# A two-block transformer on eight cores: the scan of the first mixer in chunks of 128 tokens with a carried state

## What was changed

The scan is cut into four chunks of 128 tokens. Of the decays and of the products of B and C only the four diagonal blocks of 128x128 are made. B is transposed once per group (`btok`), x is scaled a second time by the decay to the end of its chunk (`XE`), and the product of the two gives a local state for each of the first three chunks (`state` on TensorE). VectorE carries the states from chunk to chunk, one operation per head and chunk (`state` on VectorE). The carried states are multiplied with C into a bank of their own (`yc`), and VectorE multiplies that by the decays from the start of the chunk (`EC`) and adds it to the output. The cumulated step sizes now start anew in each chunk. B and C have two buffers each. What is left out below are semaphore numbers, constants and the preparation of the step sizes.

```diff
@@ -193,7 +195,9 @@
         side = list(early)
         for x in now:
             due.remove(x)
-            side.append((2 if x[1][0] == "gscale" else 7, x[1]))
+            side.append(({"gscale": 2, "state": 3}.get(x[1][0], 7), x[1]))
+            if x[1][0] == "tok":
+                due.append((no + 1, ("state", x[1][1])))
             if x[1][0] == "gsum":
                 due.append((no + (5 if x[1][1] == 0 else 3), ("gscale", x[1][1])))
         mine = gates[:]
@@ -212,10 +216,8 @@
             due.append((no + 2 + (n == 20), ("tok", n - 16)))
         elif n >= 37:
             g = n - 36
-            due.append((no + 2, ("mix", g, 0)))
-            due.append((no + 2, ("mix", g, 1)))
-            due.append((no + 3, ("mix", g, 2)))
-            due.append((no + 4, ("mix", g, 3)))
+            due.append((no + 2, ("mix", g)))
+            due.append((no + 2, ("btok", g)))
 
     def zed(n):
         steps.append(("zed", n))
@@ -247,9 +249,9 @@
     steps.append(("dt", 2))
     tile(17)
     conv(36)
-    tile(18, [(7, ("prior",))])
-    tile(0, [(7, ("flip",))])
-    tile(1, [(1, ("mix", 0, 0)), (2, ("spread", 0)), (3, ("mix", 0, 1)), (5, ("mix", 0, 2)), (6, ("mix", 0, 3))])
+    tile(18, [(7, ("hilo",)), (7, ("flip",))])
+    tile(0, [(7, ("ends",))])
+    tile(1, [(1, ("mix", 0)), (2, ("spread", 0)), (4, ("btok", 0))])
     steps.append(("near", 0))
     conv(16)
     steps.append(("silu", 16))
@@ -261,7 +263,7 @@
     steps.append(("zsilu", 1))
     steps.append(("mul", 0))
     conv(17)
-    tile(2)
+    tile(2, [(4, ("state", 0))])
     zed(2)
     y(0)
     conv(18)
@@ -419,23 +421,26 @@
...
-    LL = [low(f"LL{i}", [128, 2, 1664], F32, ph2) for i in range(2)]
-    BC = low("BC", [128, 2, S], F32, ph2)
+    LL = [low(f"LL{i}", [128, 2, S], F32, ph2) for i in range(2)]
+    BC = low("BC", [128, 4, S], F32, ph2)
     tri = low("tri", [128, S], F32, ph2)
     pick = low("pick", [128, 32], F32R, ph2)
-    before = low("before", [128, 128], F32, ph2)
     U = [low(f"U{i}", [128, S + 3], F32, ph2) for i in range(2)]
     CV = [low(f"CV{i}", [128, S], F32, ph2) for i in range(2)]
     XD = low("XD", [128, 4, 4, 128], F32, ph2)
-    CB = [low(f"CB{i}", [128, 1280], F32, ph2) for i in range(2)]
+    CB = [low(f"CB{i}", [128, S], F32, ph2) for i in range(2)]
     CH = low("CH", [128, S], F32R, ph2)
     HQ = low("HQ", [128, 128], F32R, ph2)
     CM = low("CM", [128, 128], F32, ph2)
+    BT = [low(f"BT{i}", [128, 3 * 128], F32, ph2) for i in range(2)]
+    XE = [low(f"XE{i}", [128, 3, 128], F32, ph2) for i in range(2)]
+    ST = [low(f"ST{i}", [128, 3, 128], F32, ph2) for i in range(2)]
+    EC = [low(f"EC{i}", [128, 3 * 128], F32, ph2) for i in range(2)]
+    WE = low("WE", [128, 3, 32], F32, ph2)
+    AE = low("AE", [128, 2, 32], F32, ph2)
     DTT = low("DTT", [128, 4, 32], F32, ph2)
-    NCT = low("NCT", [128, 4, 32], F32, ph2)
     CMT = low("CMT", [128, 4, 32], F32, ph2)
     negA = low("negA", [128, 1], F32, ph2)
-    prior = low("prior", [128, 1], F32, ph2)
 
     DB = [low("DB1", [128, S], F32, ph2)]
     ph3 = ExitStack()
@@ -633,13 +636,16 @@
                     bk.place("sum x", 3, (s_sums, sums_no["x"]), (s_sv, taken["x"]))
                 elif side == "xscale":
                     bk.place("spread x", 3, (s_spread, spreads["x"] + 1), (s_rs, 1))
-                elif side == "prior":
-                    bk.place("prior", 3, (s_prior, 1), (s_pv, 1))
                 elif side == "flip":
-                    bk.place("flip", 3, (s_flip, 1), (s_nct, 1))
+                    bk.place("flip", 3, (s_dt_pe, DTP["flip"]), (s_dt_act, DTA["turned"]))
+                elif side == "ends":
+                    bk.place("ends", 3, (s_dt_pe, DTP["ends"]), (s_dt_act, DTA["end"]))
                 elif side == "mix":
-                    i = 4 * m[0] + m[1] + 1
-                    bk.place(("mix", m[0], m[1]), tring.next(), (s_mix, i), (s_cb, i))
+                    bk.place(("mix", m[0]), tring.next(), (s_mix, m[0] + 1), (s_cb, m[0] + 1))
+                elif side == "btok":
+                    bk.place(("btok", m[0]), tring.next(), (s_btok, m[0] + 1), (s_bt, m[0] + 1))
+                elif side == "state":
+                    bk.place(("local", m[0]), tring.next(), (s_local, m[0] + 1), (s_state, m[0] + 1))
                 elif side == "spread":
                     for h in (2 * m[0], 2 * m[0] + 1):
                         bk.place(("decay", h), cring.next(), (s_dec, h + 1), (s_ll, h + 1))
@@ -653,6 +659,7 @@
                     bk.place("spread " + s, tring.next(), (s_spread, spreads[s] + 1), (s_ynorm, 4 * m[0] + 4))
         elif what == "y":
             bk.place(("y", n), 6, (s_y, n + 1), (s_yn, n + 1))
+            bk.place(("yc", n), (4, 5)[n] if n < 2 else 3, (s_y, n + 1), (s_yn, n + 1))
     for n in range(4):
         bk.place(("oa", n), 4 + n, whole("ssm_out_a", 7), (s_res, n + 1))
     bk.place("spread g2", 2, (s_spread, spreads["g2"] + 1), (s_ynorm, 12))
@@ -898,24 +905,43 @@
...
+            elif what == "ends":
+
+                o = opened("ends")
+                w.wait_ge(s_dt_act, DTA["turned"])
+                e.matmul(o[:, 0:96], ident[:, 127:128].to_broadcast([128, 128]),
+                         CMT[:, 0:3, :].rearrange("p a b -> p (a b)"), start=True, stop=True).then_inc(s_dt_pe, 1)
             elif what == "mix":
-                g, k = m
-                n = S - 128 * k
-                o = opened(("mix", g, k))
+                g = m[0]
+                o = opened(("mix", g))
                 w.wait_ge(s_silu, max(conv_no[32 + g], conv_no[36 + g]) + 1)
-                e.matmul(o[:, 0:n], BC[:, 0, 128 * k:128 * k + 128], BC[:, 1, 128 * k:S], start=True,
-                         stop=True).then_inc(s_mix, 1)
+                for k in range(4):
+                    x = slice(128 * k, 128 * k + 128)
+                    f = e.matmul(o[:, x], BC[:, g % 2, x], BC[:, 2 + g % 2, x], start=True, stop=True)
+                f.then_inc(s_mix, 1)
+            elif what == "btok":
+                g = m[0]
+                o = opened(("btok", g))
+                w.wait_ge(s_silu, conv_no[32 + g] + 1)
+                for k in range(3):
+                    x = slice(128 * k, 128 * k + 128)
+                    f = e.transpose(o[:, x], BC[:, g % 2, x], ident[:, :])
+                f.then_inc(s_btok, 1)
+            elif what == "state":
+
+                q = m[0]
+                o = opened(("local", q))
+                w.wait_ge(s_bt, q // 4 + 1)
+                w.wait_ge(s_xd, q + 1)
+                for k in range(3):
+                    x = slice(128 * k, 128 * k + 128)
+                    f = e.matmul(o[:, x], BT[q // 4 % 2][:, x], XE[q % 2][:, k, :], start=True, stop=True)
+                f.then_inc(s_local, 1)
             elif what == "tok":
                 t = m[0]
                 o = opened(("tok", t))
@@ -961,9 +988,16 @@
             w.wait_ge(s_mul, q + 1)
             w.wait_ge(s_xd, q + 1)
             for k in range(4):
+                x = slice(128 * k, 128 * k + 128)
                 for p in range(2):
-                    m = e.matmul(y[64 * p:64 * p + 64, 128 * k:S], XD[:, k, j, 64 * p:64 * p + 64],
-                                 LL[q % 2][:, p, 512 * k:512 * k + S - 128 * k], start=k == 0, stop=k == 3)
+                    e.matmul(y[64 * p:64 * p + 64, x], XD[:, k, j, 64 * p:64 * p + 64], LL[q % 2][:, p, x], start=True,
+                             stop=True)
+            y = opened(("yc", q))
+            w.wait_ge(s_state, q + 1)
+            for k in range(3):
+                x = slice(128 * k, 128 * k + 128)
+                m = e.matmul(y[:, x], ST[q % 2][:, k, :], BC[:, 2 + q // 4 % 2, 128 * k + 128:128 * k + 256], start=True,
+                             stop=True)
             m.then_inc(s_y, 1)
 
         def first_mixer():
@@ -1374,20 +1411,29 @@
...
+            elif what == "ends":
+                w.wait_ge(*bk.full["ends"])
+                w.wait_ge(s_dt_dve, DTV["left"])
+                e.activation(AE[:, :, :].rearrange("p a b -> p (a b)"), PB[3][:, 32:96], ACT.Exp)
+                e.activation(WE[:, :, :], WE[:, :, :], ACT.Exp).then_inc(s_dt_act, 1)
+            elif what == "btok":
+                g = m[0]
+                w.wait_ge(*bk.full["btok", g])
+                if g >= 2:
+                    w.wait_ge(s_local, 4 * g - 4)
+                e.activation(BT[g % 2][:, :], PB[bk.bank["btok", g]][:, 0:384], ACT.Copy).then_inc(s_bt, 1)
 
         def decays(q):
             for h in (2 * q, 2 * q + 1):
@@ -1398,20 +1444,18 @@
                 else:
                     o = DB[h % 2]
                     w.wait_ge(s_db[h % 2], 16 * (q - 1))
-                w.wait_ge(s_nct, 1)
+                w.wait_ge(s_dt_act, DTA["turned"])
                 if q >= 2:
                     w.wait_ge(s_y, q - 1)
+                    w.wait_ge(s_yn, q - 1)
                 for k in range(4):
```

(127 more changed lines are left out.)

37 lines of the change are left out of this document (18 added, 19 removed).

## What the kernel has to compute

```python
def ssd_chunked_scan(xh, dt, A, Bm, Cm):   # h_t = exp(dt_t A) h_(t-1) + dt_t B_t x_t^T,  y_t = C_t h_t
    def step(state, inp):                  # one chunk of tokens; any chunk length gives the same y
        x_c, dt_c, B_c, C_c = inp
        cum = jnp.cumsum(dt_c * A_g, axis=1)
        L = jnp.exp(jnp.where(causal, cum[:, :, None] - cum[:, None, :], -jnp.inf))
        CB = jnp.einsum('btgn,bsgn->btsg', C_c, B_c)
        y_intra = jnp.einsum('btsg,btsgh,bsgh,bsghp->btghp', CB, L, dt_c, x_c)
        y_inter = jnp.einsum('btgn,bghpn,btgh->btghp', C_c, state, jnp.exp(cum))
        w_end = jnp.exp(cum[:, -1:] - cum) * dt_c
        new_state = state * jnp.exp(cum[:, -1])[..., None, None] + \
            jnp.einsum('bsgn,bsgh,bsghp->bghpn', B_c, w_end, x_c)
        return new_state, y_intra + y_inter
...
def mamba2_mixer(h, w_in, conv_w, conv_b, dt_bias, A_log, D_skip, g_out, w_out):
    z, xBC, dt_raw = jnp.split(h @ w_in, [D_INNER, D_INNER + CONV_DIM], axis=-1)
    xBC = jax.nn.silu(causal_depthwise_conv(xBC, conv_w, conv_b))
    ...
    y = ssd_chunked_scan(...) + D_skip[:, None] * xh
    y = y * jax.nn.silu(z)             # then a norm by group, and the product with w_out
```

## The kernel as it stood

| | before |
|---|---|
| median of 3 runs | 837.16 us |
| the profiled execution's own time | 835.94 us |
| span of its slowest core (core 5) | 834.2 us |
| spans of the eight cores | 830.1 to 834.2 us |
| mean granted TensorE clock by core | 0.973 to 0.994 |
| TensorE busy | 806.3 us (97%) |
| VectorE busy | 475.5 us (57%) |
| ScalarE busy | 340.7 us (41%) |

### Its profile

How to read it: one execution, slowest core, us unless ns; L and a number is a source line. 1 busy time by engine, 2 the same in 40 slices (tenths; PEclk the granted TensorE clock), 3 DMA queues, 4 the chain that set the end, 5 groups by cost and what they waited for, 6 DMA issues and landing times.

```text
span 834.2 us, 12017 instructions; the slowest of 8 cores (830.1 to 834.2 us)
## 1 busy us (share of the span) xinstructions
PE 806.3 (97%) x4669; PEld 589.2 (71%) x4669; DVE 475.5 (57%) x1008; ACT 340.7 (41%) x671; POOL 41.0 (5%) x112
## 2 busy tenths in 40 slices
PE   7999999999999999999999999999999999979986
PEld 6887777777777788888864658999999396323321
DVE  4979999999888675687876882422200143011001
ACT  5476988888787743423223444100011010000100
POOL 2000000301030030000010000000000000000000
PEclk8999999999999999999999999999999999998887
DMA  8341454445534223323999425999999999999994
GB/s 243 98 130 51 104 124 102 126 102 118 109 104 100 88 89 101 101 72 101 326 337 332 149 76 167 332 348 282 293 301 323 290 324 344 321 343 321 331 332 167
DMA packets 49336, 168.95 MB, mean 203 GB/s; under 512 B 5632, under 2 KB 6912, under 8 KB 49280
## 3 DMA queue, kind: packets, MB, share of 16 engines
q1 hardware_dynamic: 46032, 158.81, 59.2%
q0 software_dynamic: 2240, 7.34, 5.4%
q10 hardware_dynamic: 1008, 2.03, 0.8%
HBM read 167.83 MB, written 0.33 MB: 202 GB/s over the span
## 4 chain that ended last, share of the span: by engine, by line
PE 82%; DVE 7%; DMA 6%; ACT 3%; issue 2%; SPq 0%; DVEq 0%
PE pb L1021 14%; PE pb L854 12%; PE pb L855 11%; PE pb L856 11%; PE pb L1029 10%; PE pb L1211 5%; DMA wb<-in_ffn_out 5%; PE pb L965 4%; PE pb L1158 2%; PE pb L1228 2%; PE pb L1100 2%; PE pb L1080 2%; PE pb L1110 1%; DVE CV L1820 1%; DMA H<-in_x 1%
## 5 line engine op out<-in xcount | busy, mean ns | idle before, releaser
L854 PE MATMUL pb<-XR,wr 128*128 128x512 f32 x344 | 141.6, 412 | 0.0
L855 PE MATMUL pb<-XL,wr 128*128 128x512 f32 x344 | 135.1, 393 | 0.0
L856 PE MATMUL pb<-XR,wl 128*128 128x512 f32 x344 | 135.0, 392 | 0.0
L1648 DVE TENSOR_TENSOR wl<-raw,wr 128x1024 fp32r<-128x1024 f32 (+1 forms) x60 | 72.1, 1202 | 25.2 <-ACT wr L1345 25.1
L1345 ACT ACTIVATE wr<-raw 128x1024 fp32r<-128x1024 f32 (+1 forms) x60 | 62.3, 1038 | 58.2 <-PE pb L856 55.6
L854 PEld LDWEIGHTS pb<-XR,wr 128*128 128x128 f32 x344 | 65.1, 189 | 16.5 <-issue 3.6
L1021 PE MATMUL pb<-XW,wb 128*128 128x130 f32 (+1 forms) x640 | 74.1, 275 | 2.4 <-DVE SG L2036 1.6
L856 PEld LDWEIGHTS pb<-XR,wl 128*128 128x128 f32 x344 | 65.0, 189 | 14.4
L1021 PEld LDWEIGHTS pb<-XW,wb 128*128 128x128 f32 x640 | 72.7, 190 | 3.1 <-DVE SG L2036 2.0
L855 PEld LDWEIGHTS pb<-XL,wr 128*128 128x128 f32 x344 | 65.3, 190 | 12.7 <-issue 0.2
L1820 DVE SCALAR_TENSOR_TENSOR CV<-U,vec,CV 128x512 f32<-128x512 f32 x72 | 54.1, 752 | 2.6
(11 more groups left out here) (420 smaller groups left out, 1260.9 us busy)
## 6 DMA issues: line engine op xcount, KB each, us to landing
raw<-in_ssm_in SPq DMA_DIRECT2D x40, 512.0 KB, 3.8
wb<-in_mix_rows SPq DMA_DIRECT2D x26, 512.0 KB, 5.5
wb<-in_ffn_in SPq DMA_DIRECT2D x24, 512.0 KB, 12.4
wb<-in_ffn_out SPq DMA_DIRECT2D x17, 512.0 KB, 15.4
wb<-in_ffn_a SPq DMA_DIRECT2D x17, 512.0 KB, 18.5
DB<-cum POOLq DMA_DIRECT2D x28, 256.0 KB, 5.0
wb<-in_mla_in SPq DMA_DIRECT2D x11, 512.0 KB, 11.0
raw<-in_ssm_out_a SPq DMA_DIRECT2D x8, 512.0 KB, 3.7
```

Of the source, the lines that this page charges most:

```text
L854: e.matmul(o, r, xr, start=first, stop=False)
L855: e.matmul(o, r, xl, start=False, stop=False)
L856: return e.matmul(o, l, xr, start=False, stop=last)
L1648: e.tensor_tensor(wl[j % NS][:, 0:width(j)], raw[j % NR][:, 0:width(j)], wr[j % NS][:, 0:width(j)].bitcast(F32), ALU.subtract).then_inc(s_ ...
```

## Forecast, written ahead of the run

The prediction took the scan as bound by TensorE, never idle, with VectorE close to full and about 2% to give. 837 us plus 2 for TensorE's products and 10 for stalls made 849 us, 8 times in 10 between 834 and 868.

## Measured

New time over old: 1.0153, so slower.

| | before | after |
|---|---|---|
| median of 4 executions | 837.69 us | 850.21 us |
| ratio to before, 95% interval | | 1.0153 [1.0135, 1.0170] |
| own time of the profiled execution; spans of its eight cores | 835.94 us; 830.1 to 834.2 us | 850.44 us; 846.3 to 848.5 us |
| TensorE, VectorE, ScalarE busy on the slowest core (5 before, 7 after) | 806.3, 475.5, 340.7 us | 799.1, 484.0, 321.8 us |

A forecast was written before the change was run, and what follows sets the result against it.

The forecast's parts named there:

- the same (within 2%): Whole kernel: time within 2% of before, given 0.60; faster by over 2% had 0.03, slower by over 2% 0.37.
- TensorE's exchange of products: Scan, TensorE: 22 us of block products go, 23 to 29 us of states and products with C come; net -2 to +5 us.
- VectorE's work: Scan, VectorE: mask multiply falls from 48.4 to about 20 us, 46 us are added; net plus 8 to 13 us.
- ScalarE, forecast as -30 us: ScalarE loses some 30 us of work, which nobody waits for.
- Ten microseconds of stalls: Round trips between TensorE and VectorE: stalls of 1 to 3 us on early pairs, below 1 us on most others, 10 us in all.
- The strongest way to slower: VectorE falls behind, every round trip stalls TensorE by 1.5 us or more, 25 to 30 us over 16 pairs: 865 us.

## Looking back

### Why the prediction was right, and where steps of it missed

The prediction gave 849 us, between 834 and 868, with the same (within 2%) as the likeliest outcome. The kernel took 850.2 us against 837.7 us before, 1.0153 times as long [1.0135, 1.0170]. The main cause is TensorE standing still for VectorE: 10.7 to 13.0 us of waits on every core between 40 and 310 us, where it had stood still for 1 us, all but 1.3 us of them in the first three pairs of heads and just ahead of them. To this come 2.5 to 4.7 us, on the three cores looked at, lost to a clock that was halved behind the waits.

- **TensorE's exchange of products, forecast as -2 to +5 us: held.** (The forecast's own terms, -22, +23 to +29, -5 and +2, give -2 to +4.) The block products fell from 38.0 to 18.4 us of busy time, and the products with C (15.4 us) and the local states (13.6 us) came in. Products of B and C fell from 11.4 to 4.2 us, and transposes of B added 2.4 us. These busy times overlap at the edges of the groups, so their sum (+4.6 us) overstates it. Between the first and the last pair the stream of work itself, with idle time and lost clock taken out, was about 1 us shorter than before; three reorderings of the changed kernel, on cores that kept the full clock there, gave 1.0 to 1.1 us. The point of the change, 512 block columns in place of 1280, was worth next to nothing, as forecast, since as much new work replaced them on the engine that was full.
- **VectorE's work, forecast as +8 to +13 us: held.** Its busy time rose from 475.5 to 484.0 us. Between 120 and 240 us it was busy for 116.2 us of 120 after, 113.3 before, and TensorE was full in both. The room in the later pairs was enough: from pair 3 to pair 12 both kernels took 131.7 to 131.8 us.
- **ScalarE, forecast as -30 us: mis-sized.** It fell from 340.7 to 321.8 us, 19 us. The forecast showed no working. Added up shape by shape, the exponentials in question fell from 47.7 to 16.6 us, 31 us, but these operations overlap in the engine: those off the diagonal took 36.5 + 4.9 us of its time before, not 47.7. It decided nothing.
- **Ten microseconds of stalls: the size held, the place and the reason in part.** Forecast were 1 to 3 us on the early pairs, for a recurrence (VectorE's carrying of the states from chunk to chunk) that ends just before the heads, and under 1 us on most others. On one core the early ones were 2.9 and 0.6 us for the recurrence, 1.6 us for the scaled copies of x, and 1.8 us ahead of pair 0, where the transposes of B waited for the masking of the products of B and C; the later pairs had one wait of 1.3 us in all, so the small stalls forecast there did not come. But the largest single one, 4.85 us, was not foreseen: the local states of pair 2 sat in a bank while VectorE did two convolutions and a weight split, and the next user of that bank was the transposes of B. That is a handover of a bank and not of data. With those transposes moved one tile later the wait went but 3.2 us came back as a wait for the same recurrence, and the scan became 4.0 us shorter; with pair 2 as a whole one tile earlier it became 6.0 us shorter on the core that kept its clock.
- **The clock: missing from the forecast.** Behind the wait of 4.85 us the granted clock was 0.50, 1.2 GHz of 2.4, until 116 to 117 us. The Trainium skill, "TensorE: Matmul & The Clock Gate", Part 1, says that the low clock is the resting state and that activity releases it; the trace agrees, 1.00 before the wait and 0.50 behind it. With 20 products put into the wait, 4.8 us of added work, the clock stayed at 1.00 and the scan (first to last pair of heads) took 228.6 us instead of 231.9, 2.7 us of the difference at the place of that wait. That the total came out at 850 and not higher in spite of this is luck of two small terms: the sum had +2 us for TensorE's products where -1 was measured, and nothing for the clock.
- **The strongest way to slower, a stall in each of the 16 pairs (865 us): did not come.** From pair 3 on TensorE waited for VectorE only once, for 1.3 us. That the buffers took up VectorE's lag there is the likely reason; no run shows it.

The loss was not made good later: the last pair of heads began 13.9 to 15.4 us later than before, and the cores ended 12.1 to 18.4 us later (cores 2, 5 and 6).

Order alone won a part of the loss back. Over the cores and executions with a mean granted clock of 0.98 or more the median span was 832.6 us before the change and 846.6 us after it. It was 843.2 us with the transposes of B one tile later, and 840.9 us with two more early waits taken up by order as well, which is 5.7 of the 14.0 us. In the four kernels with another order the scans were 4 to 6 us shorter on the cores that kept all or most of their clock, and 7 to 10 us of TensorE's idle time remained in each.

What stays open: whether the remaining waits could go by order too, or whether VectorE has too much work in the early pairs. A run meant to measure the room on VectorE, with 8 us of repeated scaling in the later pairs, ran them at a granted clock of 0.81 on all cores. The clock explains some 18 of the 20.1 us that pairs 3 to 12 took longer, so the room at the full clock was not measured.

### What to carry to other kernels

- Where one engine is full, halving an algorithm's work on it is worth only the difference to what the new algorithm adds on the same engine. Price both from short operations of the profile before: here 20 us of block products and 7 us of products of B and C were removed, 29 us of states and products with C and 2 us of transposes were added, and the stream of work became about 1 us shorter.
- A new round trip between a full engine and one that runs 2 to 3 us behind cost most at the handover of a buffer whose emptying stands behind long work in the other engine's program order. Look up for each new tile what the emptying engine does just before it, and who takes the bank next.
- A wait of a few microseconds on TensorE can be paid twice: by itself, and by the clock behind it (4.85 us, and some 3 us behind them). And taking one wait away brings the engine sooner to the next: in the four reorderings here a half to 0.7 of the expected gain came in.

### What the runs showed of the hardware

- Products that carry no result, put into a wait of 4.85 us, kept the granted clock at 1.00 where it had been 0.50 for some 6 us, and left the scan 3.3 us shorter in spite of their own 4.8 us (2.7 us of it at that place).
- After shorter waits the outcome differed between cores of one execution: behind the 2.9 us wait of pair 0, core 2 was granted 0.50 between 76 and 78 us, core 6 stayed at 1.00; core 5, behind a wait of 1.8 us, was granted 0.55 there.
- A lower granted clock cost less than its number says: products of 512 columns began 0.231 us apart at 1.00, 0.263 us at 0.81 (14% more) and 0.43 us at 0.50 (85% more).
- A third granted clock, 0.81, appeared in long stretches: on cores 2 to 5 of the kernel before from about 740 us on (0.76 to 0.83), on cores 0 and 1 of the kernel with the transposes of B one tile later from about 550 to 700 us, and on all eight cores from 120 to 280 us in the kernel with more VectorE work, where 46 of the 48 spans of its six executions had a mean clock below 0.96. Why it came there is not shown. The Trainium skill, "TensorE: Matmul & The Clock Gate", Part 1, also tells of a limit at 13/16 of the clock, a whole die at a time, as soon as three of its cores run dense products. The level agrees (0.81); the condition doesn't, as all eight cores of the kernel before had 1.00 from 20 to 720 us with TensorE full in most of it, and cores 0 and 1 had 0.91 or more from 740 to 820 us beside cores 2 and 3 at 0.76 to 0.83.
- The clock fell with no wait ahead of it, too: core 0 of the kernel with the transposes of B one tile later was granted 0.50 from 720 to 760 us, with TensorE busy all of the time since 560 us.
